# Down stage of a hybrid decoder layer: where VectorE waits for the last norm's weights, and where Pool issues the embedding loads

## The edit

Pool issues the embedding load of tile j+2 ahead of its wait for the normalized rows of tile j, instead of behind the bias add of tile j. VectorE waits for the last norm's weights ahead of each "y" normalization, instead of once ahead of the whole stage; only the first of these waits can hold. Nothing else differs.

```diff
@@ pool_down
             for i in range(NDT + 3):
                 if i >= 3:
                     j = i - 3
+                    if j + 2 < NDT:
+                        pt_load(j + 2)
                     pool.wait_ge(ln_b, ("y", j)); pool.wait_ge(lnp3_in, 3)
                     x = x1b(j)
                     pool.i.tensor_tensor(x, x, lnpv[3], op=ALU.add).then_inc(*ln_ok.tick(("y", j)))
-                    if j + 2 < NDT:
-                        pt_load(j + 2)
                 if i < NDT:
                     pool.wait_ge(ln_b, ("x2", i))
                     x = x1b(i)
@@ dve_down
-            dve.wait_ge(lnp3_in, 3)
             for i in range(NDT + 3):
                 if i < NDT:
                     sums(i)
                 if i >= 3:
+                    dve.wait_ge(lnp3_in, 3)
                     normal("y", i - 3, sty, lnpv[2])
                 if i < NDT:
                     normal("x2", i, stx, lnpv[0])
```

## What the kernel has to compute

```python
def layer_norm(x, g, b):
    xf = x.astype(jnp.float32)
    mu = jnp.mean(xf, -1, keepdims=True)
    var = jnp.mean(jnp.square(xf - mu), -1, keepdims=True)
    y = (xf - mu) * lax.rsqrt(var + NORM_EPS) * g.astype(jnp.float32) + b.astype(jnp.float32)
    return y.astype(x.dtype)

def conv_ffn(x, conv_prev, w_up, conv_w, conv_b, w_down):
    ...
    y = (jax.nn.gelu(c, approximate=False) * u) @ w_down
    return y, ext[:, T:]

def trunk_layer(...):
    ...                      # GLA branch, dilated attention branch, merge
    x = layer_norm(ALPHA * x + m @ w_out, ln1_g, ln1_b)
    f, conv_new = conv_ffn(x, conv_prev, w_up, conv_w, conv_b, w_down)
    x = layer_norm(ALPHA * x + f, ln2_g, ln2_b)
    x = layer_norm(ALPHA * x + jax.nn.sigmoid(x @ w_ple_gate) * (pe @ w_ple_proj), ln3_g, ln3_b)
    return x, S.astype(s0.dtype), conv_new, new_kv
```

## Where the time went without the edit

| | |
|---|---|
| measured, three runs | 2178.97 us median (2177.12 to 2292.33) |
| profiled execution | 2172.28 us, span of the slowest core (core 5) 2171.2 us |
| spans of the 8 cores | 2153.9 to 2171.2 us |
| busy over the span | PE 1996.6 us (92%), DVE 1271.9 (59%), ACT 942.2 (43%), POOL 424.8 (20%) |
| down stage on core 5 | about 1876 us to the end |
| last norm's weights | issued at 1881.1 and 1881.9 us, 24.5 us to landing (median) |
| embedding loads in the down stage | 15, 3.4 us to landing (median) |

### Profiler output for the unedited kernel

One profiled execution on the slowest core, in us unless ns is written; L12 is line 12 of the kernel. 1 busy time (PEld: TensorE's weight loads), 2 busy tenths in 40 slices (PEclk: granted clock), 3 DMA queues, 4 the chain that ended last, 5 costly groups with the idle time before them and its releaser, 6 DMA issues.

```text
span 2171.2 us, 45890 instructions; the slowest of 8 cores (2153.9 to 2171.2 us)
## 1 busy us (share of the span) xinstructions
PE 1996.6 (92%) x16675; PEld 1099.4 (51%) x16675; DVE 1271.9 (59%) x2215; ACT 942.2 (43%) x1767; POOL 424.8 (20%) x520
## 2 busy tenths in 40 slices
PE   4989999998799999999998999999799999979994
PEld 3656666665345555446664444444344444434441
DVE  1455466565455555557675433339666666469996
ACT  1343333233344444446665322227655555334443
POOL 3434444433100000000000000005200000024333
PEclk8999999998799999999998999999999999989997
DMA  9575552613868788876572532115553212512221
GB/s 151 113 157 123 104 122 62 128 38 53 150 137 174 162 171 165 162 152 121 99 135 70 94 64 42 28 34 178 165 89 60 40 32 38 99 56 83 68 77 62
DMA packets 73422, 220.28 MB, mean 101 GB/s; under 512 B 8818, under 2 KB 35314, under 8 KB 64116
## 3 DMA queue, kind: packets, MB, share of 16 engines
q0 software_dynamic: 37248, 137.74, 37.1%
q1 hardware_dynamic: 35956, 79.61, 11.2%
HBM read 315.36 MB, written 39.70 MB: 164 GB/s over the span
## 4 chain that ended last, share of the span: by engine, by line
PE 65%; DVE 10%; issue 9%; DMA 9%; ACT 3%; POOL 2%; DVEq 0%; SPq 0%; ACTq 0%; POOLq 0%
PE ps L1011 15%; PE ps L1900 14%; PE ps L1616 9%; PE ps L561 7%; PE ps L568 5%; PE ps L1604 3%; DMA scr_x<-sb_xr 2%; DMA sb_aw<-wdil 1%; PE ps L1030 1%; ACT sb_P L723 1%; DMA sb_lnp<-lnp 1%; PE ps L590 1%; DVE sb_r L2173 1%; PE ps L1151 1%; DMA sb_xa<-xa 1%
## 5 line engine op out<-in xcount | busy, mean ns | idle before, releaser
L1900 PE MATMUL ps<-sb_xT,sb_r 128*128 128x512 bf16 x1280 | 279.5, 379 | 0.0
L561 PE MATMUL ps<-sb_xa,sb_aw 128*128 128x256 bf16 (+1 forms) x2048 | 226.7, 268 | 24.7 <-DMA sb_xa<-xa 22.9
L1011 PE MATMUL ps<-sb_r,sb_xT 128*128 128x512 bf16 x1008 | 234.7, 384 | 6.3 <-DVE sb_khat L1454 6.3
L561 PEld LDWEIGHTS ps<-sb_xa,sb_aw 128*128 128x128 bf16 x2048 | 187.0, 99 | 59.4 <-issue 31.9
L1900 PEld LDWEIGHTS ps<-sb_xT,sb_r 128*128 128x128 bf16 x1280 | 124.4, 98 | 146.3
L1011 PEld LDWEIGHTS ps<-sb_r,sb_xT 128*128 128x128 bf16 x1008 | 97.9, 99 | 123.8 <-issue 17.5
L568 PE MATMUL ps<-sb_aw,sb_xa 128*128 128x512 bf16 x576 | 138.1, 384 | 18.1 <-DVE sb_rtmp L774 10.7
L773 DVE TENSOR_TENSOR sb_rtmp<-ps,sb_tab 128x512 f32<-128x512 f32 (+1 forms) x128 | 83.8, 655 | 102.2 <-PE ps L561 98.0
L1425 DVE CAST sb_vb<-ps 128x512 bf16<-128x512 f32 x64 | 44.2, 691 | 157.9 <-PE ps L1011 157.9
L1982 DVE SCALAR_TENSOR_TENSOR sb_cacc<-sb_attnT,sb_cw,sb_cacc 128x512 f32<-128x512 f32 x88 | 66.1, 751 | 104.7 <-ACT sb_cacc L1951 104.7
L779 DVE TENSOR_TENSOR sb_P<-sb_P,sb_mask 128x1024 bf16<-128x1024 bf16 x96 | 66.0, 687 | 103.4 <-ACT sb_P L723 103.4
(11 more groups left out here) (304 smaller groups left out, 3844.3 us busy)
## 6 DMA issues: line engine op xcount, KB each, us to landing
sb_xT<-xg POOLq DMA_DIRECT2D x16, 1024.0 KB, 14.7
sb_kvKA<-ka POOLq DMA_DIRECT2D x16, 1024.0 KB, 10.4
sb_kvVA<-va POOLq DMA_DIRECT2D x16, 1024.0 KB, 16.5
sb_xa<-xa POOLq DMA_DIRECT2D x8, 1280.0 KB, 10.0
sb_kvKB<-kb POOLq DMA_DIRECT2D x16, 640.0 KB, 19.8
sb_kvVB<-vb POOLq DMA_DIRECT2D x16, 640.0 KB, 22.7
sb_r<-wu POOLq DMA_DIRECT2D x20, 512.0 KB, 5.3
sb_xr<-xr SPq DMA_DIRECT2D x17, 512.0 KB, 4.8
```

Of the source, the lines that this page charges most:

```text
L561: ins = t_.matmul(ps[:, a * 256:a * 256 + n], w[0][:, k, (2 * qd + a) * 128:(2 * qd + a + 1) * 128], src(k), start=k == 0, stop=k == 7)
L1011: ins = t_.matmul(ps[:, 0:512], x_of(i, k), w(k), start=k == 0, stop=k == 7)
L1900: ins = t_.matmul(ps[:, 0:n], w[:, f % 2, k, col:col + 128], xcols(k, c)[:, 0:n], start=k == 0, stop=k == 7)
```

## Measured

Run time went down by 0.79%.

| | before | after |
|---|---|---|
| measured, median | 2178.05 us | 2163.07 us |
| ratio, 95% interval | | 0.9921 [0.9901, 0.9942] |
| profiled execution, slowest core | 2172.28 us, core 5 | 2163.32 us, core 7 |
| down stage on core 5, from its first matmul to the end | 294.6 us | 276.6 us |

The kernel is 0.8% faster, about 15 us by the medians and 17 us by the ratio. In some executions the cores of one die run at a lower granted clock and take longer, so the ratios and the profiles come from executions without that.

A forecast was written before the change was run, and what follows sets the result against it. At the down stage's start only VectorE, idle for the last norm's weights, was taken to hold the kernel back. 13.5 us there plus 4 us in the tail, 17.5 us off 2179 us, gave 2161 us, 8 in 10 between 2153 and 2168 us.

The forecast's parts named there:

- The start: Start of the down stage: VectorE's first sum comes 12.8 us earlier, TensorE's 11.79 us gap closes; about 13.5 us with clock.
- The clock: Projections behind TensorE's gap at the stage start: 6.6 us at granted clock 0.76, 4.6 us at full clock; 2 us more.
- Nothing gives it back: After the stage start: TensorE is busy 185.51 of the following 186 us, so a whole stage moves forward.
- the moved embedding loads change nothing in that stretch: Following 186 us: Pool had idled 8.11 us before its add, the load is in before TensorE asks; no gain.
- Only the 4.01 us lies on the path, since VectorE's own chain takes over, so I take 4 us: Tail: loads issued about 10 us earlier; of the waits, only VectorE's 4.01 us for the last sigmoid counts, 4 us gained.
- The other side: Down stage: gate weight fetch and earlier Pool issues cost VectorE 1.5 us per tile, 25 us, about 2187 us; no separate chance.

## Looking back

### Why the prediction was right, and where its terms were off

The prediction was 2161 us, a sum of 13.5 us at the start of the stage and 4 us in the tail. The time was 2163.07 us, ratio 0.9921 [0.9901, 0.9942]. By the ratio the gain is 17 us (between 13 and 22 us), by the medians 15 us. In the down stage, on the mean of 8 cores, it is 15.35 us: 12.0 us at the start, 0.8 us in the middle and 2.6 us in the tail. So the two terms of the sum were each about 1.5 us too large, and the middle, put at nothing, gave a little. That 17.5 us meets the ratio's 17 us so closely is in part luck.

**Main cause.** VectorE had waited 27.53 us for the last norm's weights before a sum that doesn't use them, and with that it had kept TensorE without work for 11.79 us. With only this wait moved to its first use the kernel took 2168.99 us against 2180.07 us, ratio 0.9938 [0.9912, 0.9964], and the down stage fell from 293.15 to 280.74 us on the mean of 8 cores. That is 12.4 of the 15.35 us that the whole change takes out of the stage.

**The start: VectorE starts 12.8 us earlier, and with the clock that makes "about 13.5 us".** Right in mechanism, 1.5 us too large on the mean. The stretch from the first matmul to VectorE's first sum fell by 11.75 us, and the stretch to the embedding sum of tile 1 behind it by 12.0 us in all. What binds now is TensorE's product, on four of the eight cores after a wait for the last down weights: on core 5 those came 17.8 us into the stage where they had come after 17.0 us. The prediction was read from core 5, which gained more than the mean: from TensorE's first matmul of the stage to its down product of the third tile core 5 went from 49.1 to 36.0 us, 13.1 us less, and the mean of the 8 cores from 47.6 to 35.5 us.

**The clock.** The prediction took 2 us for work that had run at a low granted clock behind TensorE's gap. Before, 29 us around that gap had a granted clock of 0.76, between the two levels of 1.2 and 2.4 GHz; after the change a stretch of 19 us there has 1.00, the full level. On core 5 the same 20 projection matmuls of the first tile take 4.64 us (1.03 and 3.61) instead of 6.99 us (1.91 and 5.08). So that part is real. On the mean of 8 cores TensorE reached its first transposes 10.6 us earlier in the stage and gained 1.4 us more from there to the next down product, 12.0 us in all. It comes on top of TensorE's gap, not on top of VectorE's earlier start, which is 11.75 us by itself.

**"Nothing gives it back" and "the moved embedding loads change nothing in that stretch", the middle of the stage.** The first half held: with only VectorE's wait moved, the middle took 190.88 us against 190.65 us before. The second missed. With all loads issued early the middle 13 tiles took 189.15 us (mean of three kernels), with the middle loads late 190.95 us (mean of three). The prediction had the load "in before TensorE asks for it", and it wasn't: with the loads behind Pool's bias add, TensorE's embedding product began about 0.25 us after its load had landed in 166 of 312 tiles. With the loads early, the load had landed at least 9.2 us before the product in all 312. TensorE's stretch up to its last down product fell from 178.7 to 177.1 us, 1.6 of the 1.8 us. In the whole change's own profile the middle gained only 0.8 us: on two of its cores TensorE waited 1.1 and 1.6 us for a bank that VectorE hadn't freed.

The store of a finished tile changed as well. In the kernel before, a 64 KB embedding load was issued 0.13 us ahead of the 512 KB store, and the store took 2.9 to 3.0 us to land. With the load elsewhere it took 2.6 to 2.7 us. VectorE's waits for the residual load that the store's landing releases fell from 2.56 to 1.45 us a core. What that is worth in time isn't shown, as TensorE's stretch stayed at 176.8 us on cores on which VectorE waited up to 2.46 us.

**"Only the 4.01 us lies on the path, since VectorE's own chain takes over, so I take 4 us".** This step missed on size: with the loads moved alone, the tail gave 2.5 us. VectorE's wait for the last sigmoid did vanish, and the steps between the last tiles fell from 9.85 and 12.83 us to 9.46 and 9.47 us, which are 3.75 us. But 1.2 us came back at the end. VectorE, now early, does its scaled sum of tile 16 while Pool adds the bias of tile 15, and the two halves take 2.52 us instead of 1.28 us. With Pool's add held back until that sum was written, they took 1.28 us again and the last stretch fell from 14.77 to 13.53 us. The gated product just before it, which has one input in PSUM, kept its 1.28 us while the same Pool add ran. The Trainium skill, in SBUF — State Buffer, section "Who interferes with whom", says that a VectorE instruction with two SBUF inputs contends with a GpSimd instruction that reads SBUF, and one with at most one SBUF input, outside the 2-port perf modes, doesn't; by that rule the sum of two SBUF tiles waits and the gated product doesn't, and the trace agrees.

TensorE's waits in the tail (9.86 and 5.68 us for the loads) did not go to zero either. They became 7.45 and 3.13 us for a bank that VectorE hadn't freed yet. That cost nothing, as VectorE's chain sets the end there: its only waits left in the last three tiles on core 5 are three of 1.98 us, for ScalarE's part of the norm.

**The other side.** The rival was that VectorE would work while the gate weight is still being fetched, and that the earlier issues on Pool stand in the way of its adds, 1.5 us for each of 17 tiles. With the loads moved alone the stage was 3.2 us shorter, not longer, and the ratio was 0.9971 [0.9949, 0.9993]. With VectorE's wait moved alone the middle took 0.2 us more than before.

### What to carry to other kernels

Put a wait in front of the first instruction that reads the data, and price a wait that is set too early by the gap it leaves on the engine behind it (11.79 us on TensorE here), not by its own 27.53 us. When a wait in a tail is taken away, ask what the released engine will then run beside: 1.2 of 3.75 us came back here, because VectorE's sum fell on Pool's add. Issue a load ahead of waits and work that it doesn't depend on: behind Pool's add it landed just as TensorE wanted it, in about half of the middle tiles, and TensorE, which had no slack there, lost 1.6 us by waits of a few tenths of a microsecond each.

### What the runs showed of the hardware

A 512 KB store by SyncE's queue landed in 2.9 to 3.0 us where GpSimd had issued a 64 KB load 0.13 us ahead of it, and in 2.6 to 2.7 us where that load was issued later (medians of 12 or 13 stores on each of 24 cores either way).

TensorE's embedding products that waited for their load began 0.24 to 0.3 us after it had landed (166 products).

VectorE's scaled sum with both tensors in SBUF took 2.52 us for two halves when Pool's add of 2.35 us was under way, and 1.28 us when it wasn't. On core 5 after the change Pool's add had still 1.37 us to run when the sum began, close to the difference. In the middle of the stage, where Pool adds beside it in every tile, the sum takes 2.52 to 2.55 us in all six kernels.
